# Pooling differences as running sums on GpSimd over transposed rows, in place of products with a pooling matrix

**Trace summary.** The page is one execution under the profiler, slowest core; times in us unless marked ns, Lnnn a source line. Parts: engine busy times, 40 slices in busy tenths (PEclk is TensorE's granted clock), DMA queues, the critical chain, the costliest instruction groups (busy, mean ns, idle before and its releaser), DMA issues.

```text
span 936.9 us, 12768 instructions
## 1 busy us (share of the span) xinstructions
PE 926.7 (99%) x4311; PEld 759.3 (81%) x4311; DVE 551.0 (59%) x896; ACT 501.0 (53%) x825; POOL 44.7 (5%) x84
## 2 busy tenths in 40 slices
PE   8999999999999999999999999999999999999997
PEld 6888888887778888888888888888877888888886
DVE  4655465559756655555476555564787474554644
ACT  6554454557637545545365455453675374554543
POOL 1010100010001001001010000000100000000000
PEclk9999999999999999999999999999999999999999
DMA  7867778855245677786465657646434276465441
GB/s 241 296 157 206 215 169 237 291 171 211 91 135 165 206 218 201 179 239 169 127 222 198 210 191 249 209 157 213 135 138 148 75 253 206 169 208 195 154 160 45
DMA packets 123532, 174.66 MB, mean 186 GB/s; under 512 B 8384, under 2 KB 99696, under 8 KB 123248
## 3 DMA queue, kind: packets, MB, share of 16 engines
q1 hardware_dynamic: 117600, 165.43, 52.8%
q0 software_dynamic: 2848, 6.38, 5.7%
q10 hardware_dynamic: 3056, 2.49, 0.8%
HBM read 173.14 MB, written 4.19 MB: 189 GB/s over the span
## 4 chain that ended last, share of the span: by engine, by line
PE 97%; DVE 1%; ACT 1%; issue 0%; POOLq 0%; POOL 0%; DVEq 0%
PE ps L1014 30%; PE ps L1017 29%; PE ps L1015 29%; PE ps L1112 2%; PE ps L1024 1%; PE ps L1025 1%; PE ps L1228 1%; PE ps L1100 1%; PE ps L1244 1%; PE ps L1256 1%; DVE xt_lo L772 1%; PE ps L1272 1%; PE ps L1074 0%; ACT xt_hi L506 0%; PE ps L1365 0%; PE ps L1216 0%
## 5 line engine op out<-in xcount | busy, mean ns | idle before, releaser
L1014 PE MATMUL ps<-w_hi,xt_hi 128*128 128x512 f32 x856 | 341.5, 399 | 2.9 <-DVE w_lo L758 1.6
L1015 PE MATMUL ps<-w_lo,xt_hi 128*128 128x512 f32 x856 | 333.6, 390 | 0.0
L758 DVE SCALAR_TENSOR_TENSOR w_lo<-w_raw,gains,w_hi 128x512 fp32r<-128x512 f32 x416 | 284.7, 746 | 76.4 <-ACT w_hi L491 75.5
L1017 PE MATMUL ps<-w_hi,xt_lo 128*128 128x512 f32 x856 | 329.0, 390 | 0.0
L491 ACT ACTIVATE w_hi<-w_raw,gains 128x512 fp32r<-128x512 f32 x408 | 260.8, 714 | 73.5 <-PE ps L1017 73.4
L749 DVE TENSOR_TENSOR w_lo<-w_raw,w_hi 128x1024 fp32r<-128x1024 f32 x104 | 122.7, 1222 | 123.7 <-ACT w_hi L484 123.5
L1014 PEld LDWEIGHTS ps<-w_hi,xt_hi 128*128 128x128 f32 x856 | 160.8, 188 | 41.2 <-issue 4.0
L1017 PEld LDWEIGHTS ps<-w_hi,xt_lo 128*128 128x128 f32 x856 | 160.7, 188 | 34.4
L1015 PEld LDWEIGHTS ps<-w_lo,xt_hi 128*128 128x128 f32 x856 | 161.0, 188 | 30.5
L484 ACT ACTIVATE w_hi<-w_raw 128x1024 fp32r<-128x1024 f32 x104 | 104.4, 1052 | 116.4 <-PE ps L1017 116.3
L1014 PE MATMUL ps<-w_hi,gt_hi 128*128 128x512 f32 (+1 forms) x356 | 138.7, 390 | 0.0
(11 more groups left out here) (87 smaller groups left out, 408.8 us busy)
## 6 DMA issues: line engine op xcount, KB each, us to landing
w_raw<-in_ffn_w_down_dram SPq DMA_DIRECT2D x88, 512.0 KB, 4.2
w_raw<-in_ffn_w_gate_dram SPq DMA_DIRECT2D x86, 512.0 KB, 4.0
w_raw<-in_ffn_w_up_dram SPq DMA_DIRECT2D x86, 512.0 KB, 5.1
w_raw<-in_w_in_dram SPq DMA_DIRECT2D x32, 512.0 KB, 4.8
w_raw<-in_w_out_dram SPq DMA_DIRECT2D x16, 512.0 KB, 5.4
bias_scratch<-in_rpb_dram POOLq DMA_DIRECT2D x32, 96.0 KB, 6.4
bias<-bias_scratch POOLq DMA_DIRECT2D x2, 1536.0 KB, 6.9
pool_m<-in_pool_matrix_dram ACTq DMA_DIRECT2D x1, 1024.0 KB, 9.7
```

What stands on the lines that cost most here:

```text
L758: nc.vector.scalar_tensor_tensor(w_lo[slot][:, part], w_raw[slot][:, part], g, w_hi[slot][:, part].bitcast(F32), ALU.mult, ALU.subtract).t ...
L1014: nc.tensor.matmul(o, hi, wh, start=start, stop=False)
L1015: nc.tensor.matmul(o, hi, wl, start=False, stop=False)
L1017: last = nc.tensor.matmul(o, lo, wh, start=False, stop=bool(stop))
```

**Starting point.**

| | before |
|---|---|
| time, median of 3 runs | 939.23 us (939.0 to 939.24) |
| time of the profiled execution | 939.0 us |
| its span, first to last instruction | 936.9 us |
| TensorE (PE) busy | 926.7 us, 99% |
| VectorE (DVE) busy | 551.0 us, 59% |
| ScalarE (ACT) busy | 501.0 us, 53% |
| GpSimd (POOL) busy | 44.7 us, 5% |
| mean granted TensorE clock | 0.999 |
| chain that ended last | PE 97%, DVE 1%, ACT 1% |

**Computes.**

```python
POOL_WINDOWS = (2, 4, 8, 16)

def multiscale_pool(p, w_pool, scale):        # p: (1, 256, 512), 4 groups of 128 channels
    csum = jnp.concatenate([jnp.zeros((b, 1, c)), jnp.cumsum(p, axis=1)], axis=1)
    for g, w in enumerate(POOL_WINDOWS):
        lo = jnp.clip(t - w // 2, 0, s)
        hi = jnp.clip(t - w // 2 + w, 0, s)
        mean = (cg[:, hi] - cg[:, lo]) / (hi - lo)
        outs.append(mean - p[:, :, g * 128:(g + 1) * 128])
    y = jnp.einsum("bsgc,gcd->bsgd", jnp.stack(outs, axis=2), w_pool)
    return y.reshape(b, s, c) * scale
# mixing stage: x = x + concat([attention, multiscale_pool(p)]) @ w_out
```

**Modification.** TensorE now transposes p (8 transposes in each layer, after the first tile of the last projection), VectorE copies them into padded rows `pool_t` (channels on partitions, tokens along the row), and GpSimd forms the window sums by doubling, multiplies by one over the count, and subtracts p. The pooling matrix (1 MB) is no longer loaded. VectorE's copies stand ahead of the last two `normalise`.

```diff
-        pool_m = sb("pool_m", [P, TT, N_GROUPS, SEQ])
+        pool_t = sb("pool_t", [P, N_GROUPS, PADDED])
+        window_sums = [sb(f"window_sums{n}", [P, 2, PADDED]) for n in range(2)]
+        per_count = sb("per_count", [P, N_GROUPS, SEQ])
...
+            def window_differences(layer):
+                step = layer * WINDOW_STEPS
+                for j in range(2):
+                    pool.wait_ge(pool_t_stored, layer * 2 + j + 1)
+                    inp = pool_t[:, 2 * j:2 * j + 2, :]
+                    n = PADDED
+                    for level in range(2 * j + 2):
+                        shift = 2 ** level
+                        n -= shift
+                        first = 1 if level == 2 * j + 1 else 0
+                        out = window_sums[level % 2]
+                        nc.gpsimd.tensor_tensor(out[:, first:, 0:n], inp[:, first:, 0:n],
+                                                inp[:, first:, shift:shift + n], ALU.add
+                                                ).then_inc(window_step, 1)
+                        step += 1
+                        pool.wait_ge(window_step, step)
+                        if level >= 2 * j:
+                            e = level - 2 * j
+                            w = POOL_WINDOWS[level]
+                            at = PAD - w // 2
+                            nc.gpsimd.tensor_tensor(diff_t(level), out[:, e, at:at + SEQ],
+                                                    per_count[:, level, :], ALU.mult
+                                                    ).then_inc(window_step, 1)
+                            step += 1
+                        inp = out
+                    pool.wait_ge(window_step, step)
+                    nc.gpsimd.tensor_tensor(
+                        z[:, j, 1, :].rearrange("p (e q) -> p e q", e=2),
+                        z[:, j, 1, :].rearrange("p (e q) -> p e q", e=2),
+                        pool_t[:, 2 * j:2 * j + 2, PAD:PAD + SEQ], ALU.subtract
+                    ).then_inc(diff_stored, 1)
...
             rstd_of(1)
+            window_differences(0)
             rstd_of(2)
...
-            def store_diffs(layer, j):
-                dve.wait_ge(diff_ready, layer * 2 + (j + 1))
-                nc.vector.tensor_copy(z[:, j, 1, :], ps[:, 4 + j, :]).then_inc(diff_stored, 1)
+            def store_pool_t(layer, j):
+                dve.wait_ge(pool_t_ready, layer * 2 + (j + 1))
+                nc.vector.tensor_copy(
+                    pool_t[:, 2 * j:2 * j + 2, PAD:PAD + SEQ],
+                    ps[:, 4 + j, :].rearrange("p (e q) -> p e q", e=2)).then_inc(pool_t_stored, 1)
...
                 normalise(layer, 5)
+                for j in range(2):
+                    store_pool_t(layer, j)
                 normalise(layer, 6)
                 normalise(layer, 7)
                 store_kv(layer, 3, 0)
-                store_diffs(layer, 0)
                 mix_unit(layer, 8)
-                store_diffs(layer, 1)
                 store_kv(layer, 3, 1)
...
-                    for k in range(TT):
-                        first = POOL_FROM * k
-                        last = nc.tensor.matmul(
-                            ps[:, 4 + j, (g % 2) * SEQ + first:(g % 2 + 1) * SEQ],
-                            z[:, k, 2, g * P:(g + 1) * P], pool_m[:, k, g, first:],
-                            start=(k == 0), stop=(k == TT - 1))
-                last.then_inc(diff_ready, 1)
+                    for t in range(TT):
+                        to = (g % 2) * SEQ + t * P
+                        last = nc.tensor.transpose(ps[:, 4 + j, to:to + P],
+                                                   z[:, t, 2, g * P:(g + 1) * P], ident[:, :])
+                last.then_inc(pool_t_ready, 1)
...
                 project_z(layer, 3, 0, after={1: lambda: t(2), 3: lambda: s(3), 5: lambda: t(3),
-                                              7: lambda: t(4)})
-                project_z(layer, 3, 1, after={1: lambda: (t(5), pool_differences(layer, 0)),
-                                              3: lambda: (pool_differences(layer, 1), t(6)),
-                                              5: lambda: t(7)})
+                                              7: lambda: (t(4), transpose_pooled(layer, 0),
+                                                          transpose_pooled(layer, 1))})
+                project_z(layer, 3, 1, after={1: lambda: t(5), 3: lambda: t(6), 5: lambda: t(7)})
```

More of the change, by code:

```diff
@@ L35 @@
 N_GROUPS = len(POOL_WINDOWS)
-POOL_FROM = 128 - max(POOL_WINDOWS) // 2
+PAD = max(POOL_WINDOWS) // 2
+PADDED = SEQ + 2 * PAD
 D_FF = 2816
@@ L50 @@
 SLOTS = 3
+WINDOW_STEPS = sum(2 * j + 2 + 2 for j in range(2))
 DELTAS = ROWS + 2
@@ L224, in trunk @@
         heads_t_lo_ready = sem("heads_t_lo_ready")
-        diff_ready = sem("diff_ready")
+        pool_t_ready = sem("pool_t_ready")
+        pool_t_stored = sem("pool_t_stored")
+        window_step = sem("window_step")
         diff_stored = sem("diff_stored")
+        constants_ready = sem("constants_ready")
         pooled_ready = sem("pooled_ready")
@@ L364, in _ @@
             nc.gpsimd.memset(eps[:, :], RMS_EPS).then_inc(eps_ready, 1)
+            nc.gpsimd.memset(pool_t[:, :, 0:PAD], 0.0)
+            nc.gpsimd.memset(pool_t[:, :, PAD + SEQ:], 0.0)
+            for g, w in enumerate(POOL_WINDOWS):
+                nc.gpsimd.memset(per_count[:, g, w // 2:SEQ - w // 2 + 1], 1.0 / w)
+                for q in [*range(w // 2), *range(SEQ - w // 2 + 1, SEQ)]:
+                    count = min(q + w // 2, SEQ) - max(q - w // 2, 0)
+                    nc.gpsimd.memset(per_count[:, g, q:q + 1], 1.0 / count)
@@ new lines, in _ @@
+            nc.gpsimd.memset(window_sums[0][:, 0, 0:1], 0.0).then_inc(constants_ready, 1)
+            pool.wait_ge(constants_ready, 1)
+            def window_differences(layer):
[29 more added lines that the diff above has]
+                    ).then_inc(diff_stored, 1)
@@ L415, in _ @@
             rstd_of(4)
+            window_differences(1)
             rstd_of(5)
@@ L462, in load_tables @@
                 act.dma_start(mask[:, :], col_mask).then_inc(tables_loaded, 16)
-                act.dma_start(pool_m[:, :, :, :], pool_matrix.rearrange("(k p) g q -> p k g q", p=P)
-                              ).then_inc(tables_loaded, 16)
                 act.dma_start(final_gain[:, :],
@@ L979, in _ @@
                 norm(layer, 1, (MIX_SLOTS[1], mix_number(layer, 1)))
-                dve.wait_ge(tables_loaded, 48)
+                dve.wait_ge(tables_loaded, 32)
                 mix_stage(layer)
@@ L1261, in pair_v, with transpose_pooled @@
                 last.then_inc(pv_ready, 1)
-            def pool_differences(layer, j):
+            def transpose_pooled(layer, j):
                 if j == 0:
```

**Outcome.** Change in run time: +1.8%.

| | before | after |
|---|---|---|
| time, median | 939.12 us (938.59 to 939.24, 4 runs) | 955.95 us (955.85 to 956.5, 4 runs) |
| ratio, 95% interval | | 1.0181 (1.0169 to 1.0193), slower by 1.8% |
| time of the profiled execution | 939.0 us | 956.5 us |
| its span | 936.9 us | 954.6 us |
| GpSimd busy | 44.7 us | 75.7 us |

Three parts of the page of the kernel after: busy time by engine, then GpSimd's busy share and the granted clock in 40 slices of the span, then the chain that ended last.

What follows compares the result with a forecast made beforehand. TensorE, 99% busy, sets the end. Saving 2.0 us but standing still some 6.6 us makes each layer 4.6 us slower, 948.4 us; half of a possible 4.45 us a layer for the clock brings 953 us, range 943 to 962.

Steps and rivals of the forecast that it cites:

- The main cause: Before the second half of `pool_linear`, TensorE stands still some 6.6 us a layer for GpSimd's serial chain; slower given 0.88.
- TensorE's saving: In each mixing stage, transposes in place of pooling products save TensorE 2.0 us a layer, reaching `pool_linear` at 253.6 us.
- Where the chain starts: Transposes follow at 247.9 us and end at 248.6; after the first copy of 0.68 us GpSimd starts at 249.3.
- GpSimd's own pace: GpSimd's 12 operations a layer take twice the 5.6 us floor at VectorE's pace: 11.3 us, plus 0.6 us for hand-overs.
- 11.9 us for the chain in the real kernel: GpSimd's chain ahead of `pool_linear`: 11.3 us of operations and 0.6 us of hand-overs, from 249.3 to 261.2 us.
- The clock: Behind TensorE's stall, a halved clock costs up to 4.45 us more a layer, 957 us; chance 0.6, half taken.

**Why the prediction was right, and which of its steps were off.**

The prediction was 953 us: TensorE saves 2.0 us a layer, a chain of GpSimd operations then makes it stand still for some 6.6 us, and a lower clock behind that adds 2.2 us.

**The main cause.** The kernel became 16.8 us slower because TensorE, which sets the end, waits in each layer for a serial chain of 12 GpSimd operations that stands in front of its own next products. The chain takes 15.1 us and TensorE has other work for only some of that; it stands still for 7.79 us twice, 15.6 us together. With 12 operations of the same sizes kept but TensorE waiting for only two of them (the pooling differences are then not formed), the kernel took 939.3 us, within the noise of before (ratio 1.0002, 0.9992 to 1.0011); with GpSimd's adds and multiplications left out, it took 935.84 us. The 3.5 us between these two are what GpSimd's load costs by slowing VectorE when TensorE does not wait for the chain. By layer, from the timelines: TensorE arrives 1.76 us earlier in layer 0 (1.74 in layer 1), waits 7.79 us, and needs 2.2 us (3.2) more for the products behind the wait: 8.3 and 9.3 us, 17.6 us of the 17.7 us between the spans of the two profiled executions.

**TensorE's saving: right.** The prediction gave it 2.0 us a layer for transposes in place of products; it was 1.76 us, and with the subtractions alone on GpSimd 3.2 us of the two layers' 3.5 us showed in the time.

**Where the chain starts: wrong.** The prediction had the transposes at 247.9 us and GpSimd at work from 249.3. They came at 246.11 and 247.52, because the program puts them behind the first tile of the last projection, and the prediction had taken the place of the old products, two steps into the second tile. That made the forecast of the chain's end 1.8 us too late.

**GpSimd's own pace: right.** Twice VectorE's pace, 11.3 us, and 0.6 us for hand-overs were forecast. With VectorE's splits of two output units cut to 8 columns the chain took 11.56 us. The factor of two was a guess from GpSimd operations of two columns, which show the cost of a short operation and no pace, so that it fitted is partly luck. The Trainium skill, GPSIMD Engine Reference, section 3.1, has a GpSimd add at 1.96 times VectorE's time for 2,048 elements. This case's runs agree roughly: 1,098 ns for an add of 542 elements is 2.03 ns an element, against 1.19 ns from VectorE's 1,222 ns for 1,024, a factor of 1.7; a subtraction of 512 elements took 1,282 ns, 2.50 ns an element, a factor of 2.1.

**The step that failed: 11.9 us for the chain in the real kernel.** It took 15.1 us; the prediction had summed GpSimd's time as if VectorE did not touch it. While VectorE's splits with two inputs in SBUF ran, an add of 542 elements took 2.07 us and not 1.09, and two such splits 3.76 us and not 2.35. With the splits cut to 8 columns the chain was 3.5 us shorter, the wait fell from 7.79 to 4.24 us, and the kernel took 947.99 us instead of 955.95. The early start and the longer chain nearly cancelled, by luck: the end was forecast at 261.2 us and came at 262.6.

**The clock: right that it falls, its size a hedge.** The prediction took a fall of the clock for likely, not certain, and charged half of a possible 4.45 us a layer, 2.2 us. It was 2.0 us in layer 0 and 3.0 us in layer 1, of the 2.2 and 3.2 us by which the products behind the wait took longer: the granted clock fell to 0.50 of full speed, 1.2 GHz, in the wait. With 31 products of zeros in the wait it stayed at 1.0, these products took 2.02 and 3.02 us less, and the kernel took 951.65 us although the wait for GpSimd ended at the same moment (262.74 us against 262.68). That the hedge came so near in layer 0 is luck; nothing in it said how long the clock would stay down. The Trainium skill, TensorE: Matmul & The Clock Gate, Part 1, says that an idle TensorE is throttled to 1.2 GHz; the trace agrees, with 0.50 in the stretch from 262 to 266 us.

In sum: 953 us forecast, 955.95 us measured, with the cause as forecast, one missing cost of 3.5 us a layer, one error of place of 1.8 us a layer the other way, and about 1.0 us more of clock in one layer. The total came so near in part because these errors cancel.

**What to carry to other kernels.**

Work moved off the busiest engine pays only if its result comes back before that engine needs it: compare the whole chain (here transposes, copy and 12 dependent operations, 16.5 us from 246.11 to 262.63) with what the engine still has to do in between (7.8 us from 246.11 to 253.87 here, and the first half of the group products, 1.02 us), not the operations with what they replace. A chain on GpSimd is to be priced with what VectorE does at the same time, as two-input work of both in SBUF came out here near the sum of the two. In layer 0, from 252.08 to 259.80, 7.7 us, the engines did four splits (4.7 us alone) and four operations of GpSimd (4.0 us with the splits cut to 8 columns). And a wait of TensorE of some microseconds can cost more than its length, through the clock behind it: here 2.0 and 3.0 us on top of 7.8.

**What the runs showed of the hardware that was not expected.**

GpSimd and VectorE did not slow each other by a share; they took turns. Start and duration of single operations beside the wait, kernel after:

```profile
253.08 2.11 DVE L801 TENSOR_TENSOR w_lo<-w_raw,w_hi 128x1024 fp32r<-128x1024 f32 x1
254.18 1.95 POOL L396 TENSOR_TENSOR window_sums<-window_sums 128x538 f32<-128x538 f32 x1
255.77 1.44 DVE L801 TENSOR_TENSOR w_lo<-w_raw,w_hi 128x1024 fp32r<-128x1024 f32 x1
256.21 1.93 POOL L396 TENSOR_TENSOR window_sums<-window_sums 128x530 f32<-128x530 f32 x1
257.13 2.09 DVE L801 TENSOR_TENSOR w_lo<-w_raw,w_hi 128x1024 fp32r<-128x1024 f32 x1
258.22 1.58 POOL L406 TENSOR_TENSOR z<-window_sums,per_count 128x256 f32<-128x256 f32 x1
```

Their ends alternate: GpSimd's add of 542 elements ends at 254.10, then a split at 255.19, an add at 256.13, a split at 257.21, an add at 258.14, a split at 259.22 and the multiplication at 259.80. Each split ends 1.08 or 1.09 us after GpSimd's operation, and each add 0.93 or 0.94 us after the split, a little less than they take alone (1.18 us, from 2.35 us for two, and about 1.09 us). So one starts in earnest when the other is done; this is inferred from the starts and ends, not shown by itself. The Trainium skill, SBUF — State Buffer, section SBUF: two separate sides, calls the ports that the two engines share an exclusive lock, held for a whole instruction, which a VectorE operation with two SBUF inputs also takes against a GpSimd operation that reads SBUF; the trace agrees with that, at 2.07 us for the add.

It also hits a VectorE operation with one tensor input, from SBUF to SBUF: the scaling of the probabilities takes 0.62 us for two tiles with GpSimd idle, 1.34 us beside GpSimd's add and multiplication, and 2.12 us beside its two subtractions of 1.30 us, while the add beside it stays at 1.09 us. A copy with a scale from PSUM that VectorE did during GpSimd's subtraction kept its time (0.74 us for 512 columns against 0.75 us before the change).
